# VectorE's picks of a PEER head, from the third head on, in three parts among the slots in place of one

**Trace summary.** How to read it: one execution, slowest core, us unless ns; L and a number is a source line. 1 busy time by engine, 2 the same in 40 slices (tenths; PEclk the granted TensorE clock), 3 DMA queues, 4 the chain that set the end, 5 groups by cost and what they waited for, 6 DMA issues and landing times. The chain is left out here.

```text
span 660.9 us, 4952 instructions; the slowest of 8 cores (624.2 to 660.9 us)
## 1 busy us (share of the span) xinstructions
PE 422.2 (64%) x1312; PEld 224.4 (34%) x1312; DVE 336.2 (51%) x785; ACT 220.2 (33%) x580; POOL 379.3 (57%) x329
## 2 busy tenths in 40 slices
PE   4674765738839879497556755685456537646665
PEld 4653664526715335134122412241112112212222
DVE  3578795544794764753472237223722283222233
ACT  4673414571232542342232214222312142222224
POOL 3343433250405533357777777777777777777760
PEclk9895896959969979989876986888798968988789
DMA  8883501996498999998888988988888798888795
GB/s 226 227 277 89 169 0 43 313 428 266 162 347 338 359 420 353 364 308 247 250 238 238 255 246 254 272 247 249 254 254 235 221 278 245 225 261 253 230 363 210
DMA packets 40654, 168.71 MB, mean 255 GB/s; under 512 B 6432, under 2 KB 6944, under 8 KB 30624
## 3 DMA queue, kind: packets, MB, share of 16 engines
q0 software_dynamic: 28224, 134.24, 64.2%
q1 hardware_dynamic: 12384, 33.97, 15.2%
HBM read 167.66 MB, written 0.52 MB: 254 GB/s over the span
## 5 line engine op out<-in xcount | busy, mean ns | idle before, releaser
L663 PE MATMUL PS<-UV,DIAG 128*128 128x512 f32 x512 | 284.1, 703 | 164.2 <-ACT DIAG L865 163.7
L1270 POOL DMA_INDIRECT UV<-uv,ROW x216 | 242.6, 1123 | 76.6 <-issue 64.9
L1205 DVE SCALAR_TENSOR_TENSOR JUNK<-UV,N 128x1024 f32<-128x1024 f32 x128 | 155.1, 1225 | 248.1 <-DMA UV<-uv,ROW 138.4
L663 PEld LDWEIGHTS PS<-UV,DIAG 128*128 128x128 f32 x512 | 105.6, 219 | 339.6 <-ACT DIAG L865 241.0
L1273 POOL DMA_INDIRECT UV<-uv,IDX x72 | 76.2, 1058 | 94.1 <-PE PS L663 57.1
L859 ACT ACTIVATE GELU<-DOT 128x1 f32<-128x1 f32 x128 | 25.8, 202 | 262.7 <-DVE JUNK L1205 262.7
L1234 POOL TENSOR_TENSOR WL<-WRAW,WH 128x512 fp32r<-128x512 f32 x26 | 35.8, 1381 | 61.0 <-ACT WH L689 60.7
L865 ACT ACTIVATE DIAG<-consts,COEF 128x128 f32<-128x128 f32 x128 | 51.4, 401 | 7.0 <-PE PS L663 2.9
L689 ACT CAST WH<-WRAW 128x512 fp32r<-128x512 f32 x56 | 32.4, 617 | 21.9 <-DMA WRAW<-w_in 21.7
L862 ACT ACTIVATE COEF<-GELU,GW 128x1 f32<-128x1 f32 x128 | 37.7, 294 | 4.2
L933 DVE TENSOR_TENSOR WL<-WRAW,WH 128x512 fp32r<-128x512 f32 x30 | 29.0, 1009 | 18.7 <-ACT WH L689 18.7
(11 more groups left out here) (201 smaller groups left out, 435.7 us busy)
## 6 DMA issues: line engine op xcount, KB each, us to landing
WRAW<-w_in SPq DMA_DIRECT2D x56, 256.0 KB, 4.4
WQ<-w_q SPq DMA_DIRECT2D x4, 2048.0 KB, 18.3
WO<-w_out SPq DMA_DIRECT2D x2, 2048.0 KB, 12.1
UV<-uv,ROW POOLq DMA_INDIRECT x216, 5.2
XRAW<-x_t SPq DMA_DIRECT2D x8, 256.0 KB, 7.4
UV<-uv,IDX POOLq DMA_INDIRECT x72, 8.5
SUB<-sub_t SPq DMA_DIRECT2D x2, 512.0 KB, 8.4
masks<-level_masks SPq DMA_DIRECT2D x1, 512.0 KB, 5.3
```

What stands on the lines that cost most here:

```text
L663: mm = pe.matmul(bank(2 + i), DIAG[n % 4][:, :], UV[n % RING][:, D + i * 512:D + (i + 1) * 512], start=False, stop=n == SLOTS - 1)
L1205: dve.scalar_tensor_tensor(out=JUNK[n % 2][:, :], in0=UV[n % RING][:, 0:D], scalar=1.0, in1=N2[:, :], op0=ALU.mult, op1=ALU.mult, accum_ou ...
L1270: pool.indirect_dma_start(UV[n % RING][:, a * 512:(a + 1) * 512], None, quarter, bass.IndirectOffsetOnAxis(ap=ROW[:, a, n:n + 1], axis=0)) ...
```

**Old kernel.**

- time, median of 3 runs: 661.69 us
- span of the profiled execution, core 0 (the slowest): 660.9 us
- spans of the other cores: 624.2 to 651.2 us
- core 0: busy PE / DVE / ACT / POOL: 422.2 / 336.2 / 220.2 / 379.3 us
- core 0: software DMA queue (the gathers): 134.24 MB, 64.2% of the engines' span
- core 0: quarter gathers (line 1270): x216, mean 1123 ns
- core 0: whole gathers (line 1273): x72, mean 1058 ns
- core 0: VectorE's dot product of a slot (line 1205): x128, mean 1225 ns

**Reference program.**

```python
def one_block(xb):
    qh = jnp.einsum('td,dhk->thk', xb, wq)
    s1 = jnp.einsum('thk,hnk->thn', qh[..., :PEER_HALF], sub_keys[:, 0])
    s2 = jnp.einsum('thk,hnk->thn', qh[..., PEER_HALF:], sub_keys[:, 1])
    v1, i1 = lax.top_k(s1, PEER_TOPK)
    v2, i2 = lax.top_k(s2, PEER_TOPK)
    T = xb.shape[0]
    cand = (v1[..., :, None] + v2[..., None, :]).reshape(T, PEER_HEADS, PEER_TOPK * PEER_TOPK)
    cand_idx = (i1[..., :, None] * PEER_N_KEYS + i2[..., None, :]).reshape(T, PEER_HEADS, PEER_TOPK * PEER_TOPK)
    top_s, pos = lax.top_k(cand, PEER_TOPK)
    idx = jnp.take_along_axis(cand_idx, pos, axis=-1)
    g = jax.nn.softmax(top_s.astype(jnp.float32), axis=-1).astype(xb.dtype)
    ue = u[idx]
    act = jax.nn.gelu(jnp.einsum('thkd,td->thk', ue, xb))
    ve = v[idx]
    return jnp.einsum('thk,thkd->td', g * act, ve)
```

**Modification.** VectorE's function `picks` is cut into `keys` (the two top 16 and their pair sums), `pairs` (the top 16 of the sums, and the maximum for ScalarE) and `experts` (the indices and the weights). For the first two heads the three parts still stand together. For the others they stand behind slots 5, 10 and 15 of the head two before. ScalarE's `picks` stays at the place of `experts`.

```diff
         def peer_steps():
-            steps = [("queries", 0), ("queries", 1), ("picks", 0), ("queries", 2), ("picks", 1)]
+            parts = ("keys", "pairs", "experts")
+            steps = [("queries", 0), ("queries", 1)] + [(part, 0) for part in parts] + [("queries", 2)]
+            steps += [(part, 1) for part in parts]
             for h in range(PEER_HEADS):
-                steps += [("slot", h * TOPK + k) for k in range(TOPK // 2)]
-                if h + 3 < PEER_HEADS:
-                    steps.append(("queries", h + 3))
-                steps += [("slot", h * TOPK + k) for k in range(TOPK // 2, TOPK)]
-                if h + 2 < PEER_HEADS:
-                    steps.append(("picks", h + 2))
+                for k in range(TOPK):
+                    steps.append(("slot", h * TOPK + k))
+                    if k == TOPK // 2 - 1 and h + 3 < PEER_HEADS:
+                        steps.append(("queries", h + 3))
+                    if k % 5 == 0 and k and h + 2 < PEER_HEADS:
+                        steps.append((parts[k // 5 - 1], h + 2))
             return steps
...
-                def picks(h):
+                def keys(h):
 
                     if h == 0:
                         first_picks()
-                    hs = slice(h * TOPK, (h + 1) * TOPK)
                     dve.wait_ge(sc_done, h + 1)
...
+                def pairs(h):
+                    hs = slice(h * TOPK, (h + 1) * TOPK)
                     dve.wait_ge(su_used, h + 1)
...
+
+                def experts(h):
+                    hs = slice(h * TOPK, (h + 1) * TOPK)
                     keys_at(TOPP[:, :], TOPK, TOPK, 4)
```

More of the change, by code:

```diff
@@ L867, in program @@
                 for what, n in peer_steps():
-                    {"queries": queries, "picks": picks, "slot": slot}[what](n)
+                    if what == "queries":
+                        queries(n)
+                    elif what == "experts":
+                        picks(n)
+                    elif what == "slot":
+                        slot(n)
                 act.activation(spare[:, 1:2], eps, ACT.Sqrt)
@@ L1208, in program @@
                 for what, n in peer_steps():
-                    if what == "picks":
-                        picks(n)
+                    if what == "keys":
+                        keys(n)
+                    elif what == "pairs":
+                        pairs(n)
+                    elif what == "experts":
+                        experts(n)
                     elif what == "slot":
```

**After the run.** The edit saved 1.0% of the run time.

Over 20 runs of each the kernel took 658.32 us with the change and 661.35 us before. The ratio is 0.9899 with a 95% interval of 0.986 to 0.9939: 1.0% faster, about 6.7 us. The profiled execution spans 650.4 us (660.9 before), again with core 0 as the slowest; the others span 620.1 to 645.4 us. Every ratio here, and every median, count or range that is given for core 0 or called comparable, leaves out the executions in which one die ran at a lower clock, which is why the medians of all 20 runs differ by only 3 us.

A forecast was written before the change was run, and what follows sets the result against it. The prediction took core 0's gathers to bound the kernel, with GpSimd setting the pace from slot 40 and DMA engines busy before it. Its terms summed to 0 to -0.6 us, so it forecast 661 us, range 654 to 667 us.

The forecast's parts named there:

- core 0 decides: Whole kernel: core 0 is the slowest, 10 us behind the next one, so its gathers decide.
- GpSimd's issues set its pace from slot 40 on: Core 0 from slot 40: GpSimd is busy 70 to 71 us per full 100 us window with quarter gathers alone.
- before slot 40 the DMA engines stay busy through a pause: Before slot 40: GpSimd stands up to 11 to 16 us around picks, DMA engines stay at 0.97 and 0.99.
- the sum drawn from it: Before slot 40: splitting gives back at most 0.03 x 16 + 0.01 x 16 = 0.6 us of transfer time.
- the eight buffers cover a piece of picks: From slot 40: GpSimd isn't held up after a piece; 0.3 + 0.9 us waited for buffers, 300 to 640 us.
- some 12 us: VectorE: a head's picks are some 12 us of work in one piece.
- The quarter gathers' busy time: GpSimd from slot 40: busy 70 to 71 us in each full 100 us window with the quarter gathers alone.
- The way in which it could end faster: Before slot 40: shorter pauses raise core 0's rate a tenth over some 80 us, 8 us earlier; over 1% faster: 0.13.
- within 1%: Whole kernel: the time stays within 1% of before, chance 0.79.
- no change: Whole kernel: forecast of 661 us, with a range of 654 to 667 us.
- a sum of 0 to -0.6 us: Core 0: all effects of splitting the picks together, 0 to -0.6 us.

**Why the prediction was half right.**

**The main cause.** On core 0, the slowest, slots 0 to 39 are gathered whole and most of slots 40 to 119 in four quarters each. There GpSimd's issuing of gathers sets the pace, and the stretch can only start once VectorE's dot product of slot 32 has been done, since slot 40 takes that slot's buffer. Before, the fourth head's picks stood as one piece of 9.3 us right ahead of that dot product, and GpSimd stood 11.06 us before slot 40; with the change 4.05 us. The time from the first gather to slot 40 fell from 112.9 to 105.6 us. With nothing cut and that one piece moved seven slots ahead it fell to 105.4 us, and core 0 ended 7.6 us earlier by its medians (659.8 to 652.2 us). With everything cut but that piece it stayed at 113.3 us. In eleven traces on several chips it was 105.2 to 106.4 us wherever this piece was cut or moved, and 112.9 to 113.6 us wherever it stood whole in front of slot 32.

**Where the rest came from.** With all picks cut but the fourth head's, core 0 still ended 3.6 us earlier (656.2 us, median of five, against 659.8). In the quarter stretch a gather whose issue starts while a dot product runs stands until about 0.8 us behind its end. These stands summed to 40.7 us before and to 34.4 and 28.9 us in two traces of the change. The stretch less the stands is 302.5 to 303.2 us in seven traces of these kernels (four others are of a chip on which VectorE stood still by itself, and GpSimd has other waits there), also in the one in which the dot products from slot 48 on took a quarter of their columns and the stands fell to 8.9 us. So fewer stands end the stretch sooner. Whether cutting the picks makes them fewer is argued and not shown, and why it should is open: dot products then start at other points between GpSimd's issues, which was not tested by itself, and with 5.5 us between two traces of the same kernel one trace of before can't say how much its 40.7 us vary.

**What of it reached the time.** The kernel won 6.7 us over the 20 runs of each and 7.3 us when it was run again on one chip (8 runs against 16), where core 0 by itself won 8.3 us. Other cores end last in some of these runs, 4 of 16 before and 3 of 8 after, which can take some of it; the intervals of about 3 and 4 us to each side don't separate these figures.

Point by point:

- That core 0 decides, and that GpSimd's issues set its pace from slot 40 on, was right. With the dot products from slot 48 on cut to a quarter of their columns, the stretch from slot 40 to 120 shrank by 32 us, and nothing else took over within it.
- That before slot 40 the DMA engines stay busy through a pause was right too: 0.97 to 0.99 in the windows with picks, before and after, and 0.99 with the fourth head's piece moved seven slots ahead. Such a pause farther ahead is free: cutting the third head's picks took the one before slot 24 from 8.17 to 2.51 us, and slot 40 came no sooner.
- The step that failed is the sum drawn from it, that splitting can give back at most 0.6 us of transfer time before slot 40. It priced a pause of GpSimd by the DMA engines' idle time, which holds only while they are the limit. The last of those pauses ended with the first quarter gather, at 285.3 us, where the limit changes from the DMA engines to GpSimd. From there its late start counts in full, and the busy DMA engines only worked off rows that were wanted later. That term was 7.3 us (112.9 less 105.6), not 0.6.
- That the eight buffers cover a piece of picks, so that GpSimd isn't held up behind it, was read from the waits of 300 to 640 us. That window begins 15 us behind the one wait that mattered. The same view for 172 to 300 us shows it in the kernel before:

```profile
POOL UV L1270 <- PE PS L663: 11.4, 2, 11.1
```

- A head's picks were put at some 12 us. From the dot product ahead of them to the one behind them the six pieces of the kernel before took 9.3 to 9.9 us.
- The quarter gathers' busy time was taken as fixed. It held 41 us of stands behind VectorE, and shorter dot products took 32 us of them away.
- The way in which it could end faster (653 us, by evener traffic at a higher rate before slot 40) had about the right size and the wrong cause: over 172 to 300 us core 0 moved 346 GB/s before and 347 after.
- The time, 658.32 us, lies inside the range of 654 to 667 us by the range's width and not by the sum. The change sits at the edge of "within 1%" (1.0%, with an interval of 0.6 to 1.4%), so "no change" with a sum of 0 to -0.6 us was wrong.

**What to carry to other kernels.**

When the limiting engine changes along the way, a pause is priced by what it delays past the change, not by how busy the old limit is during it; so look at the waits right at the boundary, not only at those inside each stretch. A long piece of work in front of that point may not have to be cut: moved seven slots ahead, beside a pause that was there anyway, it gave core 0 the same (7.6 us), though other cores then ended last and the kernel's own ratio, 0.9957 (0.9899 to 1.0016), doesn't exclude no gain. Where GpSimd issues gathers back to back, look at how the times of single issues are spread: a mean of 1123 ns hid 945 ns of work and stands of up to 1.05 us behind another engine.

**What the runs showed of the hardware.**

A gather's issue on GpSimd is held up by VectorE's dot product, in one order only. Timeline of the kernel before, VectorE and GpSimd:

```profile
503.27 1.34 POOL L1270 DMA_INDIRECT UV<-uv,ROW  x1 [0.30 <-issue]
...
506.76 1.23 DVE L1205 SCALAR_TENSOR_TENSOR JUNK<-UV,N 128x1024 f32<-128x1024 f32 x1 [2.96 <-DMA UV<-uv,IDX]
507.41 1.39 POOL L1270 DMA_INDIRECT UV<-uv,ROW  x1 [0.30 <-issue]
...
509.11 0.95 POOL L1270 DMA_INDIRECT UV<-uv,ROW  x1 [0.30 <-issue]
509.94 1.23 DVE L1205 SCALAR_TENSOR_TENSOR JUNK<-UV,N 128x1024 f32<-128x1024 f32 x1 [1.95 <-DMA UV<-uv,ROW]
510.36 1.63 POOL L1270 DMA_INDIRECT UV<-uv,ROW  x1 [0.30 <-issue]
```

The issue at 507.41 starts inside the dot product of 506.76 to 507.99 and ends at 508.80, 0.81 us behind its end; the issue at 510.36 ends at 511.99, 0.82 us behind the end at 511.17. The issue at 509.11 had begun when a dot product started at 509.94, and took its plain 0.95 us; the dot product took its 1.23 us. So it is nearly throughout the trace from slot 40 on. Of 82 issues that began inside a dot product 72 ended 0.81 to 0.85 us behind it, and four that began in its last 0.03 us stood through the next dot product, which followed at once; only six that began in its last 0.06 us took their plain 0.94 to 0.95 us. The 57 issues during which a dot product started took 0.93 to 0.96 us, and no dot product took over 1.26 us. Four issues that began during an instruction of the picks with two inputs (128x512, 0.69 us) took 1.01 to 1.02 us. The Trainium skill, "SBUF — State Buffer", section "Who interferes with whom", says that a VectorE instruction with two inputs in SBUF contends with a GpSimd instruction that reads SBUF; the dot product has two such inputs and the gather reads its indices there, so the trace agrees. The same section calls the port pair that the two share "an exclusive lock". The trace bears this out for VectorE (up to 1.05 us added to an issue) and not for GpSimd, beside whose running issue a dot product started and ran unhindered.

The other surprise was a chip on which core 0's VectorE stood still between instructions with no releaser shown. One piece of picks took 27.4 us there (386.7 to 414.2 us, in the kernel with only the fourth head's cut) in place of 9.5, and core 0 of the kernel before ended at 676.4 us in place of 659.8. What held it wasn't found.
